# Four passes written out instead of looped, and 48 small products left out, in a two-layer encoder on one core

## The chip, the core and the metric

The kernel runs on 1 core of one Trainium2 chip. The metric is the device time of that core in microseconds (us). Its engines are TensorE (PE in the profile, with PEld for its weight loads), VectorE (DVE), ScalarE (ACT), GpSimd (POOL) and SyncE (SP). Each has its own instruction stream, and they meet only at semaphores. SyncE issues nearly all DMA transfers.

## The reference

x is 2048 rows by 1024 columns, float32. Layer 0 is retention with 4 heads (query and key width 256, value width 512) and a SiLU gate, then a layer norm; layer 1 is sliding-window attention with 16 heads on shared keys and values, again gated and normed. What matters here is the recurrence of layer 0, which the reference writes for chunks of 64 rows:

```python
def step(state, inp):
    qn, kn, vn = inp
    cross = jnp.einsum('bhcd,bhde->bhce', qn, state) * xi
    state = state * g_chunk + jnp.einsum('bhcd,bhce->bhde', kn * zeta, vn)
    return state, cross

init = jnp.zeros((bsz, RET_HEADS, RET_QK_DIM, RET_V_DIM), jnp.float32)
_, cross = lax.scan(step, init, ...)
r = inner + cross
```

The state begins at zero, so the first chunk's `cross` is zero, and the state made after the last chunk is read by nobody.

## The kernel before

**Four passes.** The 2048 rows are worked in NS = 4 blocks of SB = 512 rows. Each engine runs `Fori(0, NS) as s`, a hardware loop with its counter in a register (lines 408, 692, 780, 1078 and 1277). Whatever depends on `s` is reckoned on the engine: `Signal.at(s, n)` gives the value that a semaphore must reach as a multiple of `s` plus a constant, so most waits compare with a register that an instruction before them fills.

**Inside a pass.** All large products are split in three (`mm3`, lines 469 to 471): hi x hi, hi x lo and lo x hi, each 128x128 stationary with 512 columns moving. A pass is a list of 92 weight pairs (`PAIRS`), p = 0 to 91, grouped in 21 blocks: for each retention head a "qk", a "v" and a "g" block, then two of "ro", one "kv", and two each of "q", "gate" and "so"; a block has 4 pairs, one of "ro" 8. A pair is 24 matmuls (`slice_products`). Its weights come by `load_pair` on SyncE into one of 2 stage buffers, are rounded to w_hi by ScalarE (`make_hi`, line 728) and split to w_lo by VectorE (`make_lo`, line 904), three pairs ahead of use (AHEAD = 3, a ring of 4). `load_pair(s, p)` waits until `make_lo` of pair p - 1 has freed its stage buffer, so the three engines form a chain: VectorE's w_lo, SyncE's load, ScalarE's w_hi, VectorE's w_lo.

**Retention.** A tile is 128 rows, so a pass has 4 tiles t of each head h. During the "g" block of a head, TensorE runs `score(s, h, t)` and `retain(s, h, t)` after a pair. `retain` has 15 matmuls: 3 of the scores with the values (bank 5), 6 of the queries with the state (also bank 5, tiles qr and st), and 6 of the keys with the values, the state increment (banks 6 and 7, tile kk). VectorE adds the increment to `state` (line 1112), ScalarE and VectorE split the state for the next tile (lines 764 and 898).

**The seam between two passes.** A pass ends with a layer norm on VectorE, ScalarE and POOL, and with `split_x(s, 3)`: the last quarter of the next pass's input is rounded by ScalarE (line 755) and split by VectorE (line 930). TensorE has by then begun the next pass's first block and needs that quarter for its last pair, p = 3. SyncE stores the 4 output tiles (line 381) and then turns to `load_pair(s, 3)` of the next pass. At the top of the loop ScalarE goes on with `make_hi(s, 1)`, VectorE with `make_lo(s, 1)`. When the first block is done, ScalarE and VectorE empty its 4 banks into qrT and krT (lines 733 and 910), ScalarE only after `make_hi(s, 3)` and a rounding of the state, VectorE only after `make_lo(s, 3)` and the state's low part. The "v" block needs these banks one after another.

Of the kernel before, what the change touches and what calls it, by code (L numbers as in the profile page):

```python
# [31 lines left out]
NS = SEQ // SB  # L32
NT = SB // P
# [119 lines left out]
def build(nc, a):  # L153
    with ExitStack() as ctx:
# [53 lines left out]
        att_hi = sb("att_hi", [P, 2, P], F32R)  # L208
        att_lo = sb("att_lo", [P, 2, P], F32R)
# [58 lines left out]
        dstate_full = counted("dstate_full", 32)  # L268
# [84 lines left out]
        def _(sp):  # L353
# [51 lines left out]
                             bass.AP(a["swa_sinks"].tensor, 2 * j, [[0, CHUNK], [4, KVH], [1, 2]]))\  # L405
                    .then_inc(const_loaded, 16)

            with sp.Fori(0, NS) as s:
                for p in range(NP):
                    if p >= EARLY:  # L410
                        load_pair(s, p)
# [54 lines left out]
        def _(pe):  # L466
            def mm3(dst, lhs, rhs, start, stop):

                nc.tensor.matmul(dst, lhs[0], rhs[0], start=start, stop=False)  # L469
                nc.tensor.matmul(dst, lhs[0], rhs[1], start=False, stop=False)  # L470
                return nc.tensor.matmul(dst, lhs[1], rhs[0], start=False, stop=stop)  # L471
# [150 lines left out]
            def retain(s, h, t):  # L622

                ts = slice(t * P, (t + 1) * P)
                n = 4 * h + t
                if t == 0:
                    pe.wait_ge(acc_emptied["d"].sem, acc_emptied["d"].at(s, emptied(3 * h + 1, 3)[1]))
                    pe.wait_ge(q_split.sem, q_split.at(s, h + 1))
                pe.wait_ge(ret_ready.sem, ret_ready.at(s, n + 1))
                pe.wait_ge(r_normed.sem, r_normed.at(s, n))  # L630

                pe.wait_ge(state_split.sem, state_split.at(s, n + 1))
                values = (v_hi[:, t, :], v_lo[:, t, :])
                mm3(bank[5][:], (att_hi[:, t % 2, :], att_lo[:, t % 2, :]), values, True, False)
                for d in range(2):
                    mm = mm3(bank[5][:], (qr_hi[:, d, ts], qr_lo[:, d, ts]), (st_hi[:, d, :], st_lo[:, d, :]),
                             False, d == 1)
                mm.then_inc(r_full.sem, 1)
                for d in range(2):
                    ds = slice(d * P, (d + 1) * P)  # L640
                    mm3(bank[6 + d][:], (kk_hi[:, t % 2, ds], kk_lo[:, t % 2, ds]), values,
                        True, True).then_inc(dstate_full.sem, 1)
# [46 lines left out]
            nc.tensor.matmul(bank[7][0:HEADS, 0:NREL], table[:], onehot[:], start=True, stop=True)\  # L689
                .then_inc(bias_made, 1)  # L690

            with pe.Fori(0, NS) as s:
                for p in range(NP):
                    if p == RO1_END - 1:
                        last_pairs(s, 13, lambda: turn_x1(s, 0))
                    if p == SO1_END - 1:
                        last_pairs(s, 20)
                    if p in (RO1_END - 1, RO1_END, SO1_END - 1, SO1_END):
                        continue
                    if PAIRS[p][1] == "kv":  # L700
                        if PAIRS[p][3] == 0:
                            kv_block(s)
                        continue
                    for i in range(2):
                        slice_products(s, p, i)
                        h, j = divmod(p, HEAD_SLOTS)
                        if i == 1 and h < RH and j >= V_END:

                            if j > V_END:
                                retain(s, h, j - V_END - 1)  # L710
                            if j < G_END:
                                score(s, h, j - V_END)
                        if i == 1 and 1 <= h <= RH and j < NT:
                            turn_r(s, h - 1, j)
                        for k in range(STEPS):
                            if step_place(k) == (p, i):
                                attend(s, k)
# [3 lines left out]
        def _(act):  # L721
# [55 lines left out]
                make_hi(-1, NP - AHEAD + w)  # L777
            act.wait_ge(init_done, 5)

            with act.Fori(0, NS) as s:  # L780
                for p in range(NP):
                    if p not in (0, RO1_END, RO1_END + 1, SO1_END) and first_step(p) is None:
                        make_hi(s, p)
# [17 lines left out]
                    if h < RH and j > V_END:  # L801
                        t = j - V_END - 1
# [79 lines left out]
        def _(dve):  # L882
# [192 lines left out]
            nc.vector.tensor_copy(brow[:], bank[7][0:HEADS, 0:NREL]).then_inc(bias_copied, 1)  # L1075
            dve.wait_ge(const_loaded, 64)

            with dve.Fori(0, NS) as s:
                chain[:] = [s, 0]
                for p in range(NP):  # L1080
                    if p not in (0, RO1_END, RO1_END + 1, SO1_END) and first_step(p) is None:
# [19 lines left out]
                    if h < RH and j >= V_END:  # L1101
                        t = j - V_END - 1
                        if t >= 0:
                            n = 4 * h + t
                            dve.wait_ge(r_full.sem, r_full.at(s, n + 1))
                            link(nc.vector.bn_stats(stats[:, t, 0, :], bank[5][:]))  # L1106
                            variance(s, n, t, stats[:, t, 0:1, :])
                            for d in range(2):

                                dve.wait_ge(dstate_full.sem, dstate_full.at(s, 2 * n + d + 1))  # L1110
                                dve.wait_ge(state_ready.sem, state_ready.at(s, 2 * n + d - 1))
                                nc.vector.scalar_tensor_tensor(  # L1112
                                    out=state[:, h, d, :], in0=state[:, h, d, :], scalar=STATE_DECAY[h],
                                    in1=bank[6 + d][:], op0=ALU.mult, op1=ALU.add).then_inc(state_ready.sem, 1)
                            minus_mean(s, n, t)
# [86 lines left out]
        def _(pool):  # L1202
# [71 lines left out]
            pool.wait_ge(const_loaded, 64)  # L1274
            pool.wait_ge(bias_moved, 16 * 9)

            with pool.Fori(0, NS) as s:
                chain[:] = [s, 0]
                for p in range(NP):
                    h, j = divmod(p, HEAD_SLOTS)  # L1280
# [77 lines left out]
```

## Time and profile before

| | |
|---|---|
| three runs | 2574.91, 2575.03, 2576.13 us; median 2575.03 |
| profiled execution | time and span 2576.1 us, clock 0.988 of full speed |
| TensorE | 96% of the span busy, 12034 matmuls |
| VectorE | 62%, 2389 instructions |
| ScalarE | 34%, 1121 instructions |
| GpSimd | 21%, 424 instructions |
| DMA | 242.91 MB, mean 94 GB/s |

"Busy" counts the time in which an instruction of the engine was running. Matmuls overlap, so a matmul is shown as lasting longer than the distance to the next. Time in which the engine stood still is put beside the instruction that came after it, with the work that released it; "issue" there means that the profile shows nothing that it waited for.

### The profile page before, as it was taken

The page shows a single profiled execution, that of the slowest core. Times are in us where ns is not written, and L with a number is a line of the kernel's source. Part 1 is how long each engine was busy: PE and PEld are TensorE (multiplying, and loading weights), DVE is VectorE, ACT ScalarE, POOL GpSimd, SP SyncE. Part 2 cuts the span into 40 slices and gives each one's busy share as a digit, 9 for nine tenths or more (in the row PEclk, how much of TensorE's full clock was granted, in tenths as well). Part 3 has the DMA queues.
Part 4 walks back from the last instruction along what each step waited for, and adds up shares of the span by engine and source line. Part 5 has one row for each costly group of instructions (what it writes and reads, how often), then busy time and mean ns, then how long its engine had stood idle before and what let it go on. Part 6 is the DMA issues. An engine that isn't in the chain of part 4 may idle for free.

```text
span 2576.1 us, 34173 instructions
## 1 busy us (share of the span) xinstructions
PE 2482.4 (96%) x12034; PEld 2024.6 (79%) x12034; DVE 1607.3 (62%) x2389; ACT 868.0 (34%) x1121; POOL 548.3 (21%) x424
## 2 busy tenths in 40 slices
PE   7999999999899999999999999999998999999996
PEld 6888887778788888787778888878777888887775
DVE  6576644486766664548676576454867656645577
ACT  3323322344333333235433333223533333222352
POOL 2122311121421231102133122120212322212022
PEclk9999999999999999999999999999999999999998
DMA  5222223323322233331332222324133222242423
GB/s 170 74 66 82 81 87 127 115 66 115 116 66 74 74 90 98 115 108 56 116 115 67 81 74 90 112 93 123 50 116 115 82 73 67 84 137 69 121 74 131
DMA packets 137794, 242.91 MB, mean 94 GB/s; under 512 B 9424, under 2 KB 44768, under 8 KB 137616
## 3 DMA queue, kind: packets, MB, share of 16 engines
q1 hardware_dynamic: 137104, 239.25, 29.8%
q8 instruction: 106, 1.74, 0.3%
q0 software_dynamic: 512, 1.34, 0.3%
q14 instruction: 72, 0.59, 0.1%
HBM read 227.18 MB, written 9.18 MB: 92 GB/s over the span
## 4 chain that ended last, share of the span: by engine, by line
PE 59%; issue 23%; DVE 7%; DMA 4%; POOL 3%; ACT 3%; SPq 0%; DVEq 0%; POOLq 0%; ACTq 0%
PE acc L469 15%; PE acc L470 15%; PE acc L471 15%; DMA stage<-ret_w_in 3%; PE bank L471 3%; PE bank L469 3%; PE bank L470 3%; ACT w_hi L728 2%; DVE w_lo L904 2%; DVE qrT L345 1%; PE bank L531 1%; PE bank L661 1%; POOL z L1255 1%; DMA gb<-ln_bias 1%; DVE qrT L343 1%
## 5 line engine op out<-in xcount | busy, mean ns | idle before, releaser
L904 DVE TENSOR_TENSOR w_lo<-stage,w_hi 128x1024 fp32r<-128x1024 f32 x372 | 471.6, 1270 | 425.2 <-ACT w_hi L728 419.0
L469 PE MATMUL acc<-w_hi,actT_hi 128*128 128x512 f32 (+1 forms) x1408 | 551.3, 392 | 43.1 <-ACT qrT L733 13.9
L728 ACT ACTIVATE w_hi<-stage 128x1024 fp32r<-128x1024 f32 x372 | 391.5, 1054 | 473.5 <-PE acc L471 372.2
L470 PE MATMUL acc<-w_lo,actT_hi 128*128 128x512 f32 (+1 forms) x1408 | 540.8, 384 | 0.0
L471 PE MATMUL acc<-w_hi,actT_lo 128*128 128x512 f32 (+1 forms) x1408 | 540.8, 384 | 0.0
L469 PE MATMUL acc<-actT_hi,w_hi 128*128 128x512 f32 x1088 | 441.5, 406 | 15.6 <-DVE actT_lo L930 9.5
L470 PE MATMUL acc<-actT_lo,w_hi 128*128 128x512 f32 x1088 | 429.0, 394 | 0.0
L471 PE MATMUL acc<-actT_hi,w_lo 128*128 128x512 f32 x1088 | 427.2, 393 | 0.0
L469 PEld LDWEIGHTS acc<-w_hi,actT_hi 128*128 128x128 f32 x1408 | 269.6, 191 | 102.1 <-ACT qrT L733 15.6
L1220 POOL TENSOR_TENSOR rstd<-ve,half 128x1 f32<-128x1 f32 x96 | 63.2, 658 | 1265.7 <-DVE ve L945 1265.7
L471 PEld LDWEIGHTS acc<-w_hi,actT_lo 128*128 128x128 f32 x1408 | 269.3, 191 | 51.4
L470 PEld LDWEIGHTS acc<-w_lo,actT_hi 128*128 128x128 f32 x1408 | 269.9, 192 | 48.8
L469 PEld LDWEIGHTS acc<-actT_hi,w_hi 128*128 128x128 f32 x1088 | 206.1, 189 | 72.1 <-issue 14.7
L471 PEld LDWEIGHTS acc<-actT_hi,w_lo 128*128 128x128 f32 x1088 | 206.1, 189 | 45.9
L470 PEld LDWEIGHTS acc<-actT_lo,w_hi 128*128 128x128 f32 x1088 | 206.5, 190 | 37.9
L469 PE MATMUL acc<-w_hi,rT_hi 128*128 128x512 f32 x512 | 201.3, 393 | 0.0
L471 PE MATMUL acc<-w_hi,rT_lo 128*128 128x512 f32 x512 | 199.7, 390 | 0.0
L470 PE MATMUL acc<-w_lo,rT_hi 128*128 128x512 f32 x512 | 199.5, 390 | 0.0
L764 ACT ACTIVATE st_hi<-state 128x1024 fp32r<-128x1024 f32 x64 | 67.7, 1058 | 370.1 <-DVE state L1112 370.1
L1294 POOL TENSOR_TENSOR pr<-pr,rinv 128x512 f32<-128x512 f32 x64 | 66.6, 1041 | 426.7 <-DVE rinv L1061 426.7
L1106 DVE BATCH_NORM_STATS2 stats<-bank 128x6 f32<-128x512 f32 x64 | 44.8, 699 | 172.7 <-PE bank L471 172.7
L918 DVE TENSOR_TENSOR rT_lo<-bank,rT_hi 128x512 fp32r<-128x512 f32 x64 | 44.3, 692 | 159.3 <-ACT rT_hi L737 159.3
(128 smaller groups left out, 3278.8 us busy)
## 6 DMA issues: line engine op xcount, KB each, us to landing
stage<-ret_w_in SPq DMA_DIRECT2D x130, 512.0 KB, 3.7
stage<-ret_w_in SPq DMA_DIRECT2D x136, 256.0 KB, 2.9
stage<-ret_w_out SPq DMA_DIRECT2D x64, 512.0 KB, 3.9
stage<-swa_w_in SPq DMA_DIRECT2D x64, 512.0 KB, 3.8
stage<-swa_w_out SPq DMA_DIRECT2D x32, 512.0 KB, 4.1
xbuf<-x_turned SPq DMA_DIRECT2D x20, 512.0 KB, 5.2
z<-x_pad SPq DMA_DIRECT2D x16, 512.0 KB, 4.9
stage<-swa_w_kv SPq DMA_DIRECT2D x16, 512.0 KB, 3.4
```

The source lines that it names most:

```text
L343: link(eng.tensor_tensor(x[:, 1, :], x[:, 1, :], cos, ALU.mult))
L345: link(eng.tensor_tensor(x[:, 1, :], x[:, 1, :], tmp0, ALU.add))
L469: nc.tensor.matmul(dst, lhs[0], rhs[0], start=start, stop=False)
L470: nc.tensor.matmul(dst, lhs[0], rhs[1], start=False, stop=False)
L471: return nc.tensor.matmul(dst, lhs[1], rhs[0], start=False, stop=stop)
L728: nc.scalar.activation(w_hi[:, q % RING], stage[:, q % STAGES], ACT.Copy).then_inc(w_hi_made.sem, 1)
L764: nc.scalar.activation(st_hi[:], state[:, h], ACT.Copy).then_inc(state_hi_made.sem, 1)
L904: nc.vector.tensor_tensor(w_lo[:, q % RING], stage[:, q % STAGES], w_hi[:, q % RING].bitcast(F32), ALU.subtract).then_inc(w_split.sem, 1)
L918: nc.vector.tensor_tensor(lo, b[:].rearrange("p (e n) -> p e n", e=4), hi.bitcast(F32), ALU.subtract).then_inc(turned_lo.sem, 1)
L1106: link(nc.vector.bn_stats(stats[:, t, 0, :], bank[5][:]))
L1220: nc.gpsimd.tensor_tensor(rstd[:, i:i + 1], ve[:, i:i + 1], half[:], ALU.pow).then_inc(rstd_ready.sem, 1)
L1294: nc.gpsimd.tensor_tensor(pr[:, u % 3, :, 0:BAND], pr[:, u % 3, :, 0:BAND], rinv[:, u % 2, :].unsqueeze(2).to_broadcast([P, 4, BAND]), ALU ...
```

## The change

All five hardware loops become Python loops: the program holds the four passes one after another, `s` is a number when the program is built, and waits compare with constants. On TensorE, `retain` leaves out the 6 query-by-state matmuls where s = 0 and t = 0 (all 4 heads), and the 6 increment matmuls where s = 3 and t = 3 (all 4 heads); VectorE leaves out the two additions to `state` there, 8 in all. The semaphores that these instructions raised are raised by the engines directly.

```diff
--- before.py
+++ after.py
@@ -405,7 +405,7 @@
                              bass.AP(a["swa_sinks"].tensor, 2 * j, [[0, CHUNK], [4, KVH], [1, 2]]))\
                     .then_inc(const_loaded, 16)
 
-            with sp.Fori(0, NS) as s:
+            for s in range(NS):
                 for p in range(NP):
                     if p >= EARLY:
                         load_pair(s, p)
@@ -623,6 +623,7 @@
 
                 ts = slice(t * P, (t + 1) * P)
                 n = 4 * h + t
+                first, last = (s, t) == (0, 0), (s, t) == (NS - 1, NT - 1)
                 if t == 0:
                     pe.wait_ge(acc_emptied["d"].sem, acc_emptied["d"].at(s, emptied(3 * h + 1, 3)[1]))
                     pe.wait_ge(q_split.sem, q_split.at(s, h + 1))
@@ -631,11 +632,14 @@
 
                 pe.wait_ge(state_split.sem, state_split.at(s, n + 1))
                 values = (v_hi[:, t, :], v_lo[:, t, :])
-                mm3(bank[5][:], (att_hi[:, t % 2, :], att_lo[:, t % 2, :]), values, True, False)
-                for d in range(2):
+                mm = mm3(bank[5][:], (att_hi[:, t % 2, :], att_lo[:, t % 2, :]), values, True, first)
+                for d in range(2 * (not first)):
                     mm = mm3(bank[5][:], (qr_hi[:, d, ts], qr_lo[:, d, ts]), (st_hi[:, d, :], st_lo[:, d, :]),
                              False, d == 1)
                 mm.then_inc(r_full.sem, 1)
+                if last:
+                    pe.sem_inc(dstate_full.sem, 2)
+                    return
                 for d in range(2):
                     ds = slice(d * P, (d + 1) * P)
                     mm3(bank[6 + d][:], (kk_hi[:, t % 2, ds], kk_lo[:, t % 2, ds]), values,
@@ -689,7 +693,7 @@
             nc.tensor.matmul(bank[7][0:HEADS, 0:NREL], table[:], onehot[:], start=True, stop=True)\
                 .then_inc(bias_made, 1)
 
-            with pe.Fori(0, NS) as s:
+            for s in range(NS):
                 for p in range(NP):
                     if p == RO1_END - 1:
                         last_pairs(s, 13, lambda: turn_x1(s, 0))
@@ -777,7 +781,7 @@
                 make_hi(-1, NP - AHEAD + w)
             act.wait_ge(init_done, 5)
 
-            with act.Fori(0, NS) as s:
+            for s in range(NS):
                 for p in range(NP):
                     if p not in (0, RO1_END, RO1_END + 1, SO1_END) and first_step(p) is None:
                         make_hi(s, p)
@@ -1075,7 +1079,7 @@
             nc.vector.tensor_copy(brow[:], bank[7][0:HEADS, 0:NREL]).then_inc(bias_copied, 1)
             dve.wait_ge(const_loaded, 64)
 
-            with dve.Fori(0, NS) as s:
+            for s in range(NS):
                 chain[:] = [s, 0]
                 for p in range(NP):
                     if p not in (0, RO1_END, RO1_END + 1, SO1_END) and first_step(p) is None:
@@ -1109,6 +1113,9 @@
 
                                 dve.wait_ge(dstate_full.sem, dstate_full.at(s, 2 * n + d + 1))
                                 dve.wait_ge(state_ready.sem, state_ready.at(s, 2 * n + d - 1))
+                                if (s, t) == (NS - 1, NT - 1):
+                                    dve.sem_inc(state_ready.sem, 1)
+                                    continue
                                 nc.vector.scalar_tensor_tensor(
                                     out=state[:, h, d, :], in0=state[:, h, d, :], scalar=STATE_DECAY[h],
                                     in1=bank[6 + d][:], op0=ALU.mult, op1=ALU.add).then_inc(state_ready.sem, 1)
@@ -1274,7 +1281,7 @@
             pool.wait_ge(const_loaded, 64)
             pool.wait_ge(bias_moved, 16 * 9)
 
-            with pool.Fori(0, NS) as s:
+            for s in range(NS):
                 chain[:] = [s, 0]
                 for p in range(NP):
                     h, j = divmod(p, HEAD_SLOTS)
```

## Rows read from the trace of the kernel before

**Rows 1.** The profile's first part: engine, busy time, share of span, instructions.

```profile
span 2576.1 us, 34173 instructions
PE 2482.4 (96%) x12034; PEld 2024.6 (79%) x12034; DVE 1607.3 (62%) x2389; ACT 868.0 (34%) x1121; POOL 548.3 (21%) x424
```

**Rows 2.** TensorE in order of time, first retention tile: start us, us, instruction.

```profile
71.11 0.39 PE L469 MATMUL bank<-v_hi,att_hi 128*128 128x512 f32 x1
...
74.51 0.38 PE L616 MATMUL bank<-ident,krT 128*128 128x128 f32 x2
```

**Rows 3.** ScalarE in order of time, seam of passes 0 and 1.

```profile
661.68 1.05 ACT L755 ACTIVATE actT_hi<-xbuf 128x1024 fp32r<-128x1024 f32 x1
666.06 1.28 ACT L728 ACT_TABLE_LOAD   x1 [3.34 <-issue]
667.36 2.00 ACT L728 ACTIVATE w_hi<-stage 128x1024 fp32r<-128x1024 f32 x2
673.49 1.06 ACT L728 ACTIVATE w_hi<-stage 128x1024 fp32r<-128x1024 f32 x1 [4.13 <-DMA stage<-ret_w_in]
```

**Rows 4.** VectorE in order of time: its waits at the first and the third seam.

```profile
663.86 2.28 DVE L930 TENSOR_TENSOR actT_lo<-xbuf,actT_hi 128x1024 fp32r<-128x1024 f32 x1
668.45 2.36 DVE L904 TENSOR_TENSOR w_lo<-stage,w_hi 128x1024 fp32r<-128x1024 f32 x2 [2.31 <-ACT w_hi L728]
...
1940.45 2.36 DVE L904 TENSOR_TENSOR w_lo<-stage,w_hi 128x1024 fp32r<-128x1024 f32 x2 [2.24 <-ACT w_hi L728]
```

**Rows 5.** The chain of waits, at the start and at the first seam: start us, us, what.

```profile
31.84 5.91 DMA stage<-ret_w_in
...
669.70 3.69 DMA stage<-ret_w_in
...
673.41 0.04 ACTq L727
673.45 0.04 issue
```

**Rows 6.** TensorE in order of time: what it waited for at the three seams.

```profile
666.19 0.50 PE L469 MATMUL acc<-actT_hi,w_hi 128*128 128x512 f32 x1 [3.16 <-DVE actT_lo L930]
...
676.03 0.50 PE L469 MATMUL acc<-w_hi,actT_hi 128*128 128x512 f32 x1 [2.50 <-ACT qrT L733]
...
1314.35 0.50 PE L469 MATMUL acc<-w_hi,actT_hi 128*128 128x512 f32 x1 [0.61 <-DVE qrT L910]
...
1948.00 0.80 PE L469 MATMUL acc<-w_hi,actT_hi 128*128 128x512 f32 x1 [3.99 <-ACT qrT L733]
```

**Rows 7.** Stretches around the first seam: window, us, engines' busy time, clock, DMA share.

```profile
666.00:668.00 2.00, 1.81 (x6) 1.49 (x7) 0.14 (x1) 1.92 (x2) 0.00 (x0) 0.76 0.68 266
668.00:670.00 2.00, 2.00 (x6) 1.51 (x6) 1.55 (x2) 1.36 (x2) 0.00 (x0) 0.50 0.01 4
```

**Rows 8.** TensorE in order of time, slow stretch behind the first seam's bank wait.

```profile
677.60 0.80 PE L469 MATMUL acc<-w_hi,actT_hi 128*128 128x512 f32 x1 [0.60 <-DVE qrT L910]
...
680.33 0.58 PE L469 MATMUL acc<-w_hi,actT_hi 128*128 128x512 f32 x1
```

**Rows 9.** Instruction fetches by DMA, 33 to 669, 1941 to 2576, and 664 to 665 us.

```profile
q8 instruction: 26, 0.43, 0.3%
...
q8 instruction: 25, 0.41, 0.3%
...
q14 instruction: 1, 0.01, 1.9%
```

**Rows 10.** Weight loads' longest waits: who for whom, us in total, times, longest.

```profile
PEld bank L661 <- issue: 22.7, 64, 0.4
```

**Rows 11.** VectorE and POOL in order of time, in the first layer norm.

```profile
441.25 0.16 DVE L949 SCALAR_TENSOR_TENSOR nmr<-mv,rstd 128x1 f32<-128x1 f32 x1 [0.44 <-POOL rstd L1220]
...
440.23 0.99 POOL L1220 TENSOR_TENSOR rstd<-ve,half 128x1 f32<-128x1 f32 x1 [76.38 <-DVE ve L945]
```

## The prediction, as it was put on record

> **What bounds the kernel now.** I read the page's first part first: TensorE is busy for 2482.4 of 2576.1 us [rows 1]. The reader is to see that no other engine comes near, so the question is what TensorE does and what it waits for. The timeline of TensorE says at which rate it works: from the first product of a retention tile at 71.11 us to the transpose behind the fifteenth at 74.51 us lie 3.40 us, 0.227 us for each, although a record says 0.39 [rows 2]. At that rate it runs nearly everywhere, so work taken from it is worth its full time unless it then waits for something. Last I went to the places where it does wait. The largest that repeat lie at the three seams between passes [rows 6]: 3.16 us for VectorE's split of the input, and then, before the "v" block, 2.50 us at the first seam and 3.99 us at the third for the banks that ScalarE and VectorE empty.
>
> Why are they late? At the end of a pass ScalarE rounds its input quarter until 662.73 us (661.68 + 1.05), then does nothing for 3.34 us which the view puts down to nothing at all ("issue"), and loads its function table for 1.28 us; only then comes the first w_hi, at 667.36 [rows 3]. VectorE stands idle for it: 2.31 us at the first seam, 2.24 at the third [rows 4] and 2.29 at the second by a row like them. SyncE's load leaves when that w_lo is done, at 669.70; it lands 3.69 us later, ScalarE makes w_hi (1.06 us) and only afterwards empties the bank [rows 5, 3]. So a delay at the loop's top is handed on step by step to TensorE's wait at 676.03 [rows 6]. The fetches of instructions explain the silence: one is seen between 664 and 665 us, in the middle of ScalarE's idle time [rows 9].
>
> **The change part by part.** The sum is made against the profiled execution, 2576.1 us, which is 1.1 above the median of the three runs.
>
> *The products left out.* 4 heads x 6 matmuls in the first tile and 4 x 6 in the last: 48 x 0.227 = 10.9 us of TensorE. What comes behind them is timed from TensorE's own progress: the state increment follows the same 6 products earlier, and VectorE, ScalarE and the weight stream start from its semaphores. In the tile itself the next wait has room: the next state product comes only after another pair of 24 matmuls, 24 x 0.227 = 5.4 us, and VectorE is busy for 62% [rows 1]. In the last tile the engines that empty the "g" banks still have the other 9 products as cover. I take all 10.9. VectorE's 8 additions were not on the path: 0.
>
> *The seam.* Written out, there is no jump, and ScalarE can start w_hi at 662.8 us. Even if it still loads its table (1.28 us) it is done at 665.2, before VectorE ends its split at 666.14 [rows 3, 4]. So VectorE becomes what is late next, and the step gains just VectorE's idle time: 2.31 + 2.29 + 2.24 = 6.84 us, taken as 6.8. Does the gain reach TensorE? The load would leave at 667.4 and, after 3.69 us, land at 671.1; w_hi is done at 672.2, the state's rounding at 673.2, the first bank at 673.7 where TensorE by its own progress would be ready at 673.4; VectorE's bank would be free at 675.3 instead of 677.6. At the second seam TensorE ran slower, but it too waited for the second bank, until 1314.35 [rows 6]; 2.3 us earlier is 1312.0, and TensorE's own progress reaches it at 1311.9. So each seam gives its 2.3 us in full, and no more, because the wait for the split of the input (3.16 us) stays. Both bounds: 0, if something else is late by as much, and 3 x 2.4 = 7.2.
>
> The Trainium skill ("Runtime: NRT & Kernel Launch", section "Instruction fetch mechanics") says that a taken jump to code outside the two pages held makes the engine fetch the target before it goes on; by that rule this idle time vanishes too, and the trace agrees, with a fetch inside the 3.34 us.
>
> *TensorE's clock.* After the wait at 666.19 the granted clock fell: 0.76 and then 0.50 of full speed, that is 1.2 instead of 2.4 GHz, in the next 4 us [rows 7]. At that level the matmuls of a stretch stand 0.43 us apart, as those from 677.60 to 680.33 do (8 of them) [rows 8]. Against 0.227 I count 1.40 + 1.55 us lost at the first seam, 2.77 at the second, 2.85 at the third. The parts that lie behind the bank wait (1.55, and 2.2 of the 2.85) could go when the wait becomes shorter, 3.7 us at most; the parts before it are hidden by the chain in any case. A new slow stretch at the second seam would cost 2.8. Between these I take half of what can go: 2.0.
>
> *The waits.* 1161 register instructions a pass go, which I count in the kernel's program text. On the path they are nearly free: POOL's rstd ends at 441.22 and VectorE's dependent instruction starts at 441.25 [rows 11]. A wait of ScalarE that has long been met takes 0.04 us and 0.04 around it, between the load's landing and w_hi [rows 5]. Some 10 waits of TensorE a pass, each behind about 4 such handovers, give 160; at 0.04 us each that bounds the gain at 6.4 us. Below it is 0. The handover of 0.03 us is the nearest row to most of them, so I take 0.5.
>
> *The longer program.* Would more code cost more fetching? The larger queue fetches 26 blocks in pass 0 and 25 in pass 3, and 27 in each of those between [rows 9]. The loop's code is already brought in anew every time, and without the register instructions there is less of it. Cost 0. The transfers for data are the same ones.
>
> *The first pass's start and the end.* TensorE's 5.97 us wait at 40 us hangs on constants that arrive for VectorE, which the change leaves; the last stores likewise. 0. ScalarE's table loads, 4 at the loop's top, disappear or not at no price, as above.
>
> Sum: 10.9 + 6.8 + 2.0 + 0.5 = 20.2 us. 2576.1 - 20.2 = 2555.9 for the profiled execution, 2554.8 for the median; I say 2555.
>
> **The rivals.**
>
> *A, the forecast*, 0.66; its own range is 2551 to 2559, from the clock's +2.8 and -3.7 and some of the waits.
>
> *B, the seam keeps its length.* Something other than the jump holds ScalarE for 3.3 us, or the jump was only cheap cover for another engine: SyncE, whose loop top can't be seen because it waits for VectorE anyway. For it: "issue" is a name for not knowing. Against it: the idle time is 3.3 us three times out of three, just where the loop turns, and a fetch lies in it. Then only the products count: 2576.1 - 10.9 = 2565.2. Chance 0.10.
>
> The Trainium skill ("Advanced Engine Details and Errata", section "Control Flow Timing") prices a jump at about 51 ns and a compare with jump at 108 ns. If that were the whole price of a seam, the sum would be 10.9 + 3 x 0.16 + 0.5 = 11.9 us, and the time 2564.2, which is rival B's; the 3.34 us of the trace speak against it.
>
> *C, the waits are worth much more.* The weight loads of the attention scores begin 0.35 us after the one before ended, 64 times, 22.7 us in all, and the profile names no cause [rows 10]. If TensorE's stream of register instructions and waits is the cause, it would run smoother: the scores begin 0.32 us after the product before instead of 0.23 in the timeline, 64 x 0.09 = 5.8 us, and half of the 6.4 us above comes too: 9 us more than A, 2547. Against it: the idle is the same whether one wait or five stand ahead, so it looks like the change to a 64-row shape. Chance 0.13.
>
> *D, the straight program is slower.* One mechanism: TensorE now stops at each block of code that it fetches, as ScalarE does at the loop's top. It has some 104 blocks (26 a pass). At ScalarE's 3.3 us each that would be 343 us, 2576.1 - 20.2 + 343 = 2899; it decides from (20.2 + 5.2) / 104 = 0.24 us a block. Against it: the loop's body fetches as often, and TensorE's matmuls stay 0.227 us apart across them. Chance 0.03.
>
> *E, the earlier load is slower.* The four output stores keep the DMA engines at 0.68 until 668 us, and they are at 0.01 afterwards [rows 7]. The load that left at 669.70 had them for itself; leaving at 667.4 it meets the tail. A weight load at the start, among other transfers, took 5.91 us where this one took 3.69 [rows 5]; 2.2 us at each seam would eat the seam's gain and leave 2555.9 + 6.6 = 2562.5. Chance 0.05, since a transfer starts to move only well after its issue. The last 0.03 is for no change at all: some wait that gives the products' time back in the first and last pass.
>
> **How the numbers follow.** About 0.2%, 5.2 us, is what a measurement can tell here from no change: faster is below 2570. A, B, C and E are all faster: 0.94, and I leave 0.03 each for the same and for slower. 8 times in 10 the time should lie between C's 2547 and E's 2562; B's 0.10, D and the last case lie above.
>
> **What would show it.** In the timeline of ScalarE the 3.3 us before w_hi at each seam is gone, and VectorE's w_lo follows its split within 0.2 us. SyncE's load leaves 2.3 us earlier against the end of VectorE's split and lands in 3.7 us (5.9 if E). TensorE's wait for the banks shrinks from 2.50 and 3.99 us by that much. Matmul records fall by 48 from 12034, all in tile bank. From the "v" block of one pass to its attention steps nothing changes for passes 1 and 2; if a pass is shorter there by 2 us or more, it is C. The prediction is wrong if the first pass is not 5.4 us shorter, which would mean that VectorE or the weights were about to bind; or if gaps in TensorE appear in mid-block together with a fetch.

## The result, and the profile after

| | kernel before | changed kernel |
|---|---|---|
| time, median (lowest to highest) | 2575.58 us (2574.91 to 2576.38) | 2562.46 us (2562.13 to 2563.65) |
| ratio to the kernel before | | 0.9948 [0.9934, 0.9962] |
| same kernel, second chip series | 2576.93 | 2560.68, ratio 0.9933 [0.9919, 0.9946] |
| same kernel, third chip series | 2577.83 | 2561.34, ratio 0.9936 [0.9924, 0.9949] |

It is faster, by 13.1 us (0.5%) in the first series and by 16.2 and 16.5 in the two later ones, where 20.2 was forecast. The first time lies 0.5 us above the upper end of the range, 2562, the other two inside it; all three lie outside the 2551 to 2559 that the forecast gave its own mechanism. Some executions of two kernels below ran at a much lower granted clock (2 of 11 with all products kept, 2 of 6 of the last kernel), and every time here is the median of the others.

The profiled executions span 2576.1 us before and 2561.9 after, 14.2 apart. A span is not a time: in all runs that list both, the time is about 1.8 us longer. By that the profiled execution before took about 2577.9 us (an estimate), 2.9 above the median that the prediction subtracts from and not 1.1. There is one profile of the kernel before, and each comparison of profiles below rests on it.

The first part of the page after answers to [rows 1]:

```profile
span 2561.9 us, 30304 instructions
PE 2471.6 (96%) x11986; PEld 2016.7 (79%) x11986; DVE 1600.9 (62%) x2381; ACT 859.9 (34%) x1114; POOL 549.8 (21%) x424
```

48 matmuls and 8 additions are gone, and with them 7 instructions of ScalarE, which are loads of its function table. In order of time, the first retention tile answers to [rows 2]:

```profile
71.59 0.39 PE L469 MATMUL bank<-v_hi,att_hi 128*128 128x512 f32 x1
...
73.63 0.38 PE L616 MATMUL bank<-ident,krT 128*128 128x128 f32 x2
```

2.04 us where it was 3.40: 1.36 less for 6 matmuls, 0.227 each. The seam of passes 0 and 1 on ScalarE answers to [rows 3], on VectorE to [rows 4]:

```profile
657.16 1.04 ACT L759 ACTIVATE actT_hi<-xbuf 128x1024 fp32r<-128x1024 f32 x1
658.12 1.98 ACT L732 ACTIVATE w_hi<-stage 128x1024 fp32r<-128x1024 f32 x2
666.71 1.06 ACT L732 ACTIVATE w_hi<-stage 128x1024 fp32r<-128x1024 f32 x1 [6.61 <-DMA stage<-ret_w_in]
```

```profile
659.36 2.29 DVE L934 TENSOR_TENSOR actT_lo<-xbuf,actT_hi 128x1024 fp32r<-128x1024 f32 x1
661.57 2.35 DVE L908 TENSOR_TENSOR w_lo<-stage,w_hi 128x1024 fp32r<-128x1024 f32 x2
```

The 3.34 us of silence and the table load are both gone; w_hi follows the rounding of the input at once, VectorE goes from the split to w_lo without a pause. What TensorE waits for around that seam, against [rows 6]:

```profile
661.79 0.77 PE L469 MATMUL acc<-actT_hi,w_hi 128*128 128x512 f32 x1 [3.27 <-DVE actT_lo L934]
...
694.14 0.47 PE L469 MATMUL acc<-w_hi,actT_hi 128*128 128x512 f32 x1 [1.28 <-DVE v_lo L1103]
```

The wait for the banks (2.50 us at this seam, 3.99 at the third) isn't shorter, in this profile it is gone at all three; in each of the two later ones 0.5 to 0.9 us of it is left at two seams. In its place a wait stands that the prediction doesn't speak of: 32 us later, at the end of the "v" block, for v_lo. The sums over the whole execution, by what TensorE waited for (us in total, times, longest), before:

```profile
PE acc L469 <- DVE v_lo L1099: 10.8, 13, 1.1
```

and after:

```profile
PE acc L469 <- DVE v_lo L1103: 14.6, 15, 1.3
```

3.8 us more. The two later profiles of the same kernel show 15.6 and 16.6 us, 4.8 and 5.8 more.

To see where time is won and given back, I took four moments of TensorE in each pass from the trace in order of time: the end of its work ahead of the wait for the input's split, the first transposition of krT (head 0 has then left its "v" block, but for the last pair), the first transposition of z (all four heads done), and the start of the last matmul. The table has the change of each stretch's length, in us. Its last column compares two other kernels, of which below.

```
stretch                            before to changed:            twins with
                                first   second   third profile   v first
start to head 0, pass 0         +0.5      0.0    +0.3            -1.7
heads, pass 0 (24 products)     -5.35    -4.92   -4.94           -5.44
attention and output, pass 0    +0.4     +0.3    +0.4            -0.9
seam 1                          -3.73    -3.57   -3.82           -2.21
heads, pass 1                   +1.73    +1.76   +2.33            0.00
attention and output, pass 1    +0.2     -0.9    -2.0            +1.3
seam 2                          -2.25    -2.30   -2.17           -3.52
heads, pass 2                   +0.19    +0.73   +0.98            0.00
attention and output, pass 2    +1.5     -0.9    +0.2            -1.0
seam 3                          -4.31    -4.15   -4.30           -1.59
heads, pass 3 (24 products)     -3.71    -3.64   -3.55           -5.44
attention and output, pass 3    +0.4     +0.2    +0.4            -0.9
sum                            -14.5    -17.5   -16.3           -21.4
```

The seams give 10.0 to 10.3 us in sum, more than the 8.8 that the prediction counted for seam and clock. But in the heads behind them the sum is 3.7, 4.8 and 5.7 us short of the products' 10.9, and that is just what the wait for v_lo grew by: 3.8, 4.8 and 5.8.

The first transposition of krT stands just ahead of head 0's wait for v_lo, so the row of the seams ends before that wait. Behind it comes the first matmul of the "g" block. At the first seam of the kernel before it had no wait, at the second it had one:

```profile
700.86 0.48 PE L469 MATMUL acc<-w_hi,actT_hi 128*128 128x512 f32 x1
...
1337.54 0.51 PE L469 MATMUL acc<-w_hi,actT_hi 128*128 128x512 f32 x1 [1.14 <-DVE v_lo L1099]
```

and after, at the second:

```profile
1328.99 0.47 PE L469 MATMUL acc<-w_hi,actT_hi 128*128 128x512 f32 x1 [1.15 <-DVE v_lo L1103]
```

Counted to this matmul, the three seams give 2.2, 2.3 and 2.7 us, 7.2 in sum (6.7 and 6.6 in the later profiles). The rest of the shortfall, 0.6, 1.5 and 2.0 us, lies in the heads behind it.

The three profiles of one kernel differ by up to 3 us, and most of that lies in attention. The windows (us, busy time of PE, PEld, DVE, ACT, POOL, then granted clock, DMA share, GB/s) show why. In the first profile, in pass 2:

```profile
1720.00:1722.00 2.00, 2.00 (x12) 2.00 (x11) 1.97 (x4) 0.00 (x0) 0.00 (x0) 0.50 0.59 209
1722.00:1724.00 2.00, 2.00 (x11) 2.00 (x11) 1.64 (x5) 0.00 (x0) 0.88 (x1) 0.50 0.17 61
```

In the second, of the same kernel, in the same block:

```profile
1720.00:1722.00 2.00, 2.00 (x19) 2.00 (x18) 1.93 (x4) 0.00 (x0) 0.00 (x0) 1.00 0.75 256
```

The block follows a wait of 2.86 us in both; in one TensorE ran on at 1.2 GHz, in the other at 2.4. Such a difference says nothing about the change.

### The profile page after: what moved, and what is told of

It is laid out like the page before. It is cut to its first block, busy times and chain, and to the rows that moved or that the text cites. A ratio compares the mean times of both kernels' runs of the same rounds, so it can differ in the third digit from the quotient of the medians.

```text
span 2561.9 us, 30304 instructions
## 1 busy us (share of the span) xinstructions
PE 2471.6 (96%) x11986; PEld 2016.7 (79%) x11986; DVE 1600.9 (62%) x2381; ACT 859.9 (34%) x1114; POOL 549.8 (21%) x424
## 4 chain that ended last, share of the span: by engine, by line
PE 63%; DVE 15%; issue 14%; DMA 4%; ACT 2%; POOL 1%; SPq 0%; DVEq 0%; ACTq 0%
PE acc L469 16%; PE acc L470 16%; PE acc L471 16%; DMA stage<-ret_w_in 3%; DVE w_lo L908 3%; PE bank L471 3%; PE bank L470 3%; PE bank L469 3%; PE bank L665 2%; DVE qrT L345 2%; ACT w_hi L732 1%; PE bank L674 1%; PE bank L531 1%; PE bank L684 1%; DVE sg L340 1%
## 5 line engine op out<-in xcount | busy, mean ns | idle before, releaser
L469 PE MATMUL acc<-w_hi,actT_hi 128*128 128x512 f32 (+1 forms) x1408 | 548.2, 389 | 38.3 <-DVE v_lo L1103 14.6
L469 PE MATMUL acc<-actT_hi,w_hi 128*128 128x512 f32 x1088 | 443.0, 407 | 16.5 <-DVE actT_lo L934 9.8
```

## The experiments

All compute the same result. Each is compared with the kernel before of its own series: 2577.89 us for the first four, 2576.93 for the next four, 2577.83 for the last four.

**Were the products worth their time?** (all 48 products and 8 additions kept)

```diff
-                first, last = (s, t) == (0, 0), (s, t) == (NS - 1, NT - 1)
+                first, last = False, False
```

> The changed kernel written out as it is, but with all 48 products and the 8 additions to the state kept, as in the kernel before; it computes the same result. Theory: the products were worth their full time on TensorE (8 steps of 1.36 us), so this runs 10.9 us longer than the changed kernel, 2573.3 us, and the loops' removal alone is worth only about 2 to 3 us against the kernel before. Rival: the freed time of the last tile or the first was partly absorbed by a wait, and the removal of the loops is worth the rest: then it lies at 2568 us or below. In the trace the bank tile has 12034 matmuls again, and the wait for v_lo in each head stays.

Measured: 2572.14 us, ratio 0.9978 [0.9968, 0.9987], 5.7 us faster than before. The changed kernel's ratios lie 0.0030 to 0.0045 lower, 8 to 11.5 us. In the profiles the heads of pass 0 and of pass 3 are 5.2 and 4.2 us longer than in the changed kernel's second profile: in pass 0 the products count nearly in full, in pass 3 the longer wait for v_lo takes back over 1 us. So the theory holds, with some of the rival's absorption in it. Without the products, the loops' removal alone is worth 5.7 us here, where the seam had promised 6.8 and the expectation only 2 to 3. Its profile shows the give-back with no product left out: up to the first transposition of krT the seams give 8.8 us, and the heads are 3.3 us longer than before.

**Was it ScalarE's jump?** (ScalarE alone keeps its loop)

```diff
-            for s in range(NS):
+            with act.Fori(0, NS) as s:
```

> The changed kernel, but ScalarE alone keeps its hardware loop; same result. Theory: the whole silence at the seam was ScalarE's jump and the table load behind it, so 3.3 us of idle before the first w_hi comes back on ScalarE, VectorE stands idle about 2.3 us for it, and TensorE's wait for the banks ahead of the v block returns at each of the three seams: 3 x (2.3 to 2.5) = 6.9 to 7.4 us, 2569.5 us in all, less what ScalarE's waits on their own gain back (under 1 us). Rival: another engine's jump (VectorE's or SyncE's) was as long and as late, or the wait for v_lo in head 0 had the slack: then the time stays within 2 us of 2562.5.

Measured: 2569.07 us, ratio 0.9966 [0.9953, 0.9979]. It ran beside no changed kernel, so it was run again in the third series:

> The changed kernel with ScalarE's hardware loop kept, once more, now beside the changed kernel on the same chip. Theory: 2.2 to 2.4 us at each of three seams, 6.6 to 7.2 us, less up to 1 us for a slow stretch or a v_lo wait hidden by it: 5.5 to 7 us above the changed kernel. Rival: at most 3 us above it, the rest being scatter between chips.

Measured: 2567.81 us, ratio 0.9962 [0.9949, 0.9975], 6.5 us above the changed kernel of its series (2561.34), as the theory has it. On ScalarE the old picture is back, row for row:

```profile
657.37 1.04 ACT L759 ACTIVATE actT_hi<-xbuf 128x1024 fp32r<-128x1024 f32 x1
661.68 1.28 ACT L732 ACT_TABLE_LOAD   x1 [3.27 <-issue]
662.98 2.01 ACT L732 ACTIVATE w_hi<-stage 128x1024 fp32r<-128x1024 f32 x2
```

and on VectorE its wait for w_hi:

```profile
664.07 2.36 DVE L908 TENSOR_TENSOR w_lo<-stage,w_hi 128x1024 fp32r<-128x1024 f32 x2 [2.24 <-ACT w_hi L732]
```

ScalarE's loop accounts for nearly all of the seam: TensorE waits 4.21 us for the banks at the first seam there, and of the 10.3 us that the seams gave, 0.7 are left in this profile. The silence is 3.27 us at the first two seams and 2.08 at the third. The Trainium skill ("Runtime: NRT & Kernel Launch", section "Instruction fetch mechanics") says that a taken jump whose target lies outside the two pages held waits for a fetch of that page. The trace agrees: one block of instructions is fetched between 659 and 661 us, inside the silence. That the fetch is its cause, and not another part of the loop's turn, no run here separates.

**And SyncE's?** (SyncE alone keeps its loop, the same edit with `sp`)

> The changed kernel, but SyncE alone keeps its hardware loop; same result. Theory: SyncE's jump takes as long as ScalarE's, 3.3 us from the last of the four output stores; in the kernel before it was over by the time VectorE's w_lo let the next load go, now it is not: the load at the seam leaves about 1.5 us later, which reaches TensorE at each of three seams, 3 to 5 us in all over the changed kernel. Rival: SyncE's jump costs well under 1 us, or is hidden by the wait for w_lo: within 1 us of the changed kernel.

Measured: 2562.39 us, ratio 0.9939 [0.9926, 0.9953], 1.7 us over the changed kernel, with intervals that overlap almost fully; the rival's "within 1 us" is missed by less than the scatter. The profile decides it. In order of time, SyncE:

```profile
654.22 6.41 SPq L381 DMA_DIRECT2D out<-z  x4
662.43 10.23 SPq L360 DMA_DIRECT2D stage<-ret_w_in  x4
```

The last store is issued by 660.63 and the load leaves at 662.43, as soon as VectorE's w_lo is done (661.19 + 1.2). The jump therefore takes less than 1.8 us, if anything, and costs nothing: every stretch of that profile agrees with the changed kernel's second one within 0.3 us. The theory that a jump costs each engine 3.3 us is wrong.

**Is it the order of the waits?** Written out, waits that follow each other directly in the program reach their instruction in the opposite order from the source: ahead of the "g" block's first matmul the program has acc_emptied, then w_split, where the source has w_split first. In the kernel before, a register instruction stood between them. TensorE starts 0.14 us after v_lo's end in the changed kernel, 0.04 before. The chain of waits, before:

```profile
1336.81 0.69 DVE v_lo L1099
1337.50 0.04 issue
1337.54 0.51 PE acc L469
```

and after:

```profile
1328.24 0.61 DVE v_lo L1103
1328.86 0.14 issue
1328.99 0.47 PE acc L469
```

Two ways to mend it, by an empty instruction between waits:

```diff
+        def wait(eng, sem, v):
+            if behind[0] == nc.n_instructions:
+                eng.nop(nofuse=True)
+            eng.wait_ge(sem, v)
+            behind[0] = nc.n_instructions
...
-                        pe.wait_ge(acc_emptied[who].sem, acc_emptied[who].at(s, n))
+                        wait(pe, acc_emptied[who].sem, acc_emptied[who].at(s, n))
```

> The changed kernel with an empty instruction between any two waits that stand directly behind each other on TensorE, VectorE, ScalarE and GpSimd, so that the order of the waits stays that of the source and the last of them to be met stands on the instruction that needs it; same result. Theory: instructions that wait for several semaphores start 0.10 to 0.14 us after the last release in the changed kernel instead of 0.04 to 0.05 before, some 10 times a pass on TensorE's path and as often in the chain of VectorE and ScalarE that feeds it; put apart, the latencies return to 0.04 to 0.05 and the time falls by 2 to 3 us, to 2560 us. Rival 1: the latencies are those of straight code and not of the order: no change, 2562.5. Rival 2: the added instructions cost their own time on TensorE, several hundred of them at 0.01 to 0.04 us: 2565 or more.

and by turning the source's order:

```diff
+                    bank_free(0)
...
-                    pe.wait_ge(w_split.sem, w_split.at(s, p + 1 - AHEAD))
...
+                    pe.wait_ge(w_split.sem, w_split.at(s, p + 1 - AHEAD))
```

> The changed kernel with the order of some waits turned in the source, nothing added: on TensorE the wait for the first freed bank stands ahead of the one for the weights, on ScalarE's w_hi the one for TensorE's products ahead of the load, and at qrT and sg the one for the products first; same result. Written out, waits that stand directly behind each other end up on their instruction in the opposite order, so this puts the one that comes last in time on the instruction itself. Theory: the start after the release falls back from 0.10 to 0.14 us to 0.04 to 0.05 at these places, without the price of added instructions on VectorE; with 16 waits for v_lo at 0.09 us (1.4 us) and as much again elsewhere, 2 to 3 us below the changed kernel. Rival: the latency is hidden or moves to the next wait of TensorE: within 0.5 us of it.

Measured: apart 2562.81 us, ratio 0.9941 [0.9928, 0.9953], with no changed kernel in its series; turned 2562.72 us, ratio 0.9938 [0.9924, 0.9951], beside 2560.68 for the changed kernel of its series. The changed kernel's three ratios lie between 0.9933 and 0.9948. With the waits turned the handover is back at 0.04:

```profile
1327.78 0.61 DVE v_lo L1110
1328.39 0.04 issue
1328.43 0.50 PE acc L469
```

and the time isn't shorter. So the mechanism is real and my price for it was not: the sum of the waits for v_lo falls from 15.6 to 14.8 us, and one slow stretch more or less outweighs that. The 2 to 3 us of the theory are not seen in either run; a gain under 1 us would not be.

The reference runs of the two later series:

> The changed kernel as it is, on the same chip as the three kernels that are compared with it here. Both theories: 2562.5 us within the scatter of the runs, 13 to 15 us under the kernel before of the same chip; each of the other three is read against this run.

Measured: 2560.68 us, ratio 0.9933 [0.9919, 0.9946].

> The changed kernel as it is, on the chip of the three runs beside it, to read them against. Both theories: 13 to 16.5 us under the kernel before of the same chip, 2560 to 2563 us.

Measured: 2561.34 us, ratio 0.9936 [0.9924, 0.9949].

**Does the wait for v_lo swallow what the seam gives?** First the wait is taken out of the changed kernel, by order alone: at p = V_END of each head, v_hi and v_lo ahead of the pair's w_hi and w_lo.

```diff
-                    if p not in (0, RO1_END, RO1_END + 1, SO1_END) and first_step(p) is None:
+                    h, j = divmod(p, HEAD_SLOTS)
+                    v_first = h < RH and j == V_END
+                    if p not in (0, RO1_END, RO1_END + 1, SO1_END) and first_step(p) is None and not v_first:
                         make_lo(s, p)
-                    h, j = divmod(p, HEAD_SLOTS)
...
                                                     ALU.subtract).then_inc(acc_emptied["d"].sem, 1)
+                        make_lo(s, p)
```

> The changed kernel with one exchange in each head: at the first pair of the retention scores ScalarE makes v_hi ahead of the pair's w_hi, and VectorE makes v_lo ahead of the pair's w_lo; same result. Theory: TensorE's wait for v_lo (0.75 to 1.35 us in each head, 16 in all, about 14 us) is set by VectorE's chain, which works off a weight split that TensorE does not need before three pairs later; with v_lo first the wait is gone and the time falls by 10 to 14 us, to about 2550 us. Rival: the ring of weights has no slack there, so that the wait turns up at the next w_lo instead, and the time stays within 3 us of 2562.5.

Measured: 2543.24 us, ratio 0.9866 [0.9851, 0.9880], 34.7 us under the kernel before, 18 to 21.5 more than the changed kernel's 13.1 to 16.5: more than the 10 to 14 expected. The wait for v_lo is in no row of TensorE any more. The heads are 18.1 us shorter than in the changed kernel's first profile, and not only the 14.6 of its waits, because a wait costs more than its idle time shows: where 1.28 us of idle time are recorded, the "g" block starts 1.89 us after the score's products (at 692.25 and 694.14), and 0.36 us without the wait (688.48 and 688.84), 1.53 us for 1.28. Then the same exchange in the kernel before, loops and products kept:

> The kernel before, hardware loops and all 48 products kept, with the same exchange as in the run with v_hi and v_lo ahead of the weights; same result. It asks whether the wait for v_lo swallowed part of what the change gives. Theory: written out, TensorE reaches the end of the v block of head 0 earlier at each seam and waits for v_lo there (1.15 to 1.35 us where the kernel before waited 0, 1.14 and 0), and slow stretches saved at the seam are lost there too; without that wait the whole forecast of about 19 to 20 us shows between this kernel and its written-out twin (2543.3 us): 2562.5 to 2563.5. Rival: nothing was swallowed, the change is worth 13 to 16 us in either order: 2556.5 to 2559.5 us.

Measured: 2564.03 us, ratio 0.9947 [0.9934, 0.9960]. Between these twins the change is worth 20.8 us (2564.03 - 2543.24; the kernels before of the two series agree to 0.1 us), against 13.1 to 16.5 in the old order. The theory said 19 to 20, the rival 13 to 16. The twins ran in different series, and the intervals of their ratios leave about 5 us on either side of 20.8, so the times alone don't decide; the stretches do. First transposition of krT and of z in pass 1, loops kept:

```profile
698.50 0.38 PE L616 MATMUL bank<-ident,krT 128*128 128x128 f32 x2
...
1075.20 0.49 PE L531 MATMUL bank<-ident,z 128*128 128x128 f32 x3
```

and written out:

```profile
688.26 0.38 PE L616 MATMUL bank<-ident,krT 128*128 128x128 f32 x2
...
1064.96 0.60 PE L531 MATMUL bank<-ident,z 128*128 128x128 f32 x4
```

376.70 us in both: nothing is given back. In the table's last column the heads of passes 1 and 2 read 0.00, and those of passes 0 and 3 read 5.44, the 24 products at 0.227 us to the hundredth. That shows that what the heads gave back is the wait for v_lo. It doesn't show that the whole forecast had been hidden behind it: the seams give 7.3 us between the twins, about what they give in the old order when counted to the "g" block, and 3.2 of the 21.4 us lie in the start and in attention, for which the forecast has no term. That the twins' 20.8 comes so near the forecast's 20.2 is in that part luck.

With both, v first and the waits turned:

> The run with v_hi and v_lo ahead of the weights (2543.2 us in the first series) and the turned waits together; same result. Theory: with the wait for v_lo gone, what the order of waits is worth is what is left of it at TensorE's other waits, 0.5 to 1.5 us: 2542 us against the first series. Rival: the turned waits make the weights earlier at the seams too, where the chain of VectorE and the load still binds: 3 us, 2540. In the trace no wait for v_lo remains.

Measured: 2543.44 us, ratio 0.9869 [0.9853, 0.9885]. The turned waits bring nothing here either.

**What binds the seam now?** Two more moves on top of v first: the input's last quarter is split ahead of the norm's last tiles, and the first block's banks are emptied ahead of the split of pair 3.

```diff
                     make_lo(s, NP)
+                    split_x(s, 3)
                     begin(3)
...
                     scale(3)
-                    split_x(s, 3)
...
                         empty(s, 3 * h, 3, krT[:, 1, :])
+                        if h == 0:
+                            make_lo(s, p)
```

(and the same on ScalarE; on both engines pair 3 is left out at its old place)

> The run with v_hi and v_lo ahead of the weights, and two more moves of order at the seam: the last quarter of the next pass's input is rounded and split right after the pair before it, ahead of the layer norm's last tiles, and ScalarE and VectorE empty the first block's banks ahead of the split of pair 3; same result. Theory: the seam is bound by VectorE's and ScalarE's order of work and not by their amount: TensorE's wait for the split (3.2 us) goes at three seams, the slow stretch behind it with it or hidden, and 3 to 5 us of each seam reach the end: 9 to 15 us under 2543.3, 2530 us. Rival: the amount of VectorE's work binds there, the wait comes back ahead of the v block or of pair 4's weights: within 3 us of 2543.

Measured: 2524.62 us, ratio 0.9795 [0.9781, 0.9809], 53.2 us under the kernel before and 18.6 more than v first alone, where 9 to 15 were expected. In the profiles, 20.3 us apart, 6.2 lie ahead of head 0 of pass 0, where the same order holds, 16.8 between the heads of one pass and of the next, and 2.6 are given back elsewhere. Order was the bound, not the amount of work. TensorE's rows at the first seam show one wait:

```profile
657.07 0.50 PE L469 MATMUL acc<-w_hi,actT_hi 128*128 128x512 f32 x1 [1.09 <-DVE qrT L918]
```

and the clock (the figure after the five engines) stays at 2.4 GHz there:

```profile
655.00:657.00 2.00, 0.97 (x5) 0.47 (x3) 2.00 (x4) 0.25 (x1) 0.00 (x0) 1.00 0.91 264
657.00:659.00 2.00, 1.93 (x8) 1.61 (x9) 0.61 (x2) 0.67 (x1) 1.26 (x1) 1.00 0.85 288
```

## Why the change gave less than forecast

The changed kernel against the forecast, term by term.

*The products, 10.9:* right. A tile is 1.36 us shorter, and the twins show 5.44 + 5.44.

*The seam, 6.8, in its mechanism:* right at every step it names. ScalarE's silence goes (and comes back with its loop alone), its table load doesn't return, VectorE becomes what is late, and w_lo starts 0.1 us before the split's record ends. SyncE's load leaves 1.15 us after the end of VectorE's split (662.80 against 659.36 + 2.29) instead of 3.56, which is 2.4 earlier, and lands after 3.88 us instead of 3.69.

The seam's size, 6.8, is right too, where the chain of VectorE decides it: counted from the start of TensorE's wait for the split, VectorE is done with v_lo in head 0 2.1, 2.4 and 2.0 us earlier, and the first matmul of the "g" block 2.2, 2.3 and 2.7.

*The step that failed* is the clock's 2.0 us ("I take half of what can go") on top of "So each seam gives its 2.3 us in full". That step lets whatever TensorE saves beyond VectorE's 2.3 us reach the end, and names no wait behind the banks. I followed the gain up to the first two banks of the "v" block, where it does arrive, with the clock's part: 10.3 us in three seams. I didn't follow it to TensorE's next wait, where 3.1 of them go and 7.2 are left (3.3 and 3.7 go in the later profiles): with the clock's part the forecast had 8.8. Behind the seam VectorE is the chain. The chain of waits after the change, in order of time:

```profile
672.48 1.78 DVE sg L340
...
682.78 3.31 DVE qrT L347
686.09 1.15 DVE w_lo L908
687.25 3.80 DMA stage<-ret_w_in
691.08 1.07 ACT w_hi L732
692.17 1.23 DVE w_lo L908
693.39 0.61 DVE v_lo L1103
694.01 0.14 issue
694.14 0.47 PE acc L469
```

From the end of the bank's emptying to v_lo stands work of VectorE, ScalarE and one load, none of it TensorE's. Before, TensorE came late enough in passes 1 and 3 that this chain was done (no wait for v_lo in head 0), because it had waited for the banks and run slowly behind that; made 3.7 to 4.3 us earlier, it arrives first and waits 1.28 and 1.35 us. In pass 2 it waited already, and there the 2.3 us of the seam pass through whole (1.14 us of wait before, 1.15 after; 1.3 in the later profiles), since VectorE's chain moved by as much.

In every later head it waited already too, 0.72 to 0.93 us, and there up to 0.25 us more comes on top (0.4 in the later profiles). This second part, 0.6 to 2.0 us in all, is not the seams' gain: with ScalarE's loop kept the seams give 0.6 us to the "g" block, and the heads behind it are 2.6 us longer all the same. Its cause stays open. The slower handover, 0.1 us in each of these waits, can be a part of it, but with the waits turned the later heads still wait 0.89 to 1.13 us. The prediction had looked at the largest waits that repeat at the seams, and not at the smaller one that stands in nearly every head, 10.8 us in 13 times; that row was there to be read. Its sign "From the "v" block of one pass to its attention steps nothing changes for passes 1 and 2" failed with it: the heads are 1.7 to 2.3 us longer in pass 1, 0.2 to 1.0 in pass 2.

In sum, against 10.9 + 6.8 + 2.0 + 0.5 = 20.2: the first profile has 10.9 + 7.2 - 0.6 - 2.9 = 14.6, the second 10.9 + 6.7 - 1.5 + 1.4 = 17.5, the third 10.9 + 6.6 - 2.0 + 0.8 = 16.3, where the last figure is the start and attention, which scatter from one profile to the next. In the first profile that scatter (2.9) is more of the miss than the wait for v_lo (8.8 - 7.2 + 0.6 = 2.2); in the second and third, where the wait costs 3.6 and 4.2, it hides a part of it.

*The clock, 2.0:* at most 0.4 us of it reaches the "g" block (7.2, 6.7 and 6.6 us against the seam's own 6.8), and the picture was wrong too. Slow stretches don't go with the bank wait. At the first seam they now follow the 3.27 us wait for the split; windows as in [rows 7]:

```profile
662.00:664.00 2.00, 2.00 (x5) 1.58 (x6) 1.92 (x2) 0.00 (x0) 0.00 (x0) 0.50 0.49 168
664.00:666.00 2.00, 2.00 (x6) 1.55 (x5) 0.00 (x0) 0.00 (x0) 0.00 (x0) 0.50 0.82 264
```

13 matmuls stand 0.43 us apart, 2.7 us lost at each seam and 8.2 in all, after 8.6 before. Nor does it matter much: the second profile of the same kernel loses only 1.40 at the first seam, waits 0.93 for the banks instead, and passes on to head 0 within 0.1 us of the first (692.06 against 692.03). Only where the wait itself went, in the last experiment, did the slow stretches at the seams go too.

*The waits, 0.5:* no gain is seen. Register instructions went, and at the waits for v_lo, where two waits meet one instruction, the handover grew from 0.04 to 0.14 us; put right, it changed nothing that can be measured.

*The start, 0:* 0 to 0.5 us longer in the three profiles.

The rivals: B falls with the rows of ScalarE. E fell although its 2562.5 us is nearly the first median: the load landed in 3.88 us, not in 5.9, so the number was met by another cause. C falls: the weight loads' wait at the scores is as it was (22.8 us in 64, [rows 10]), and the heads of passes 1 and 2 became longer, not shorter. D falls: the only new gaps put down to "issue", 1.1 us once a pass, were a wait of 1.1 us for actT_lo before, and the larger instruction queue fetched 95 blocks instead of 106. What should have been a rival is the last case, "some wait that gives the time back", which had 0.03 and no place; its place was v_lo.

Open is how the scatter between executions falls out, 2 to 3 us by where TensorE's clock is low in attention; no run here steers it.

## What to carry to other kernels

Follow a gain to the next wait of the engine that should profit, and to the one after it, and ask of each whether its releaser hangs on that engine's own progress or on another chain. A small wait that stands in every block is a sign that the other chain is already the bound there; what the engine alone wins ahead of it is lost in it, and what moves the other chain too goes through. In the written-out kernel, removing that wait by order alone, and then those at the seam, was each worth more (18 us and up) than the whole change; in the kernel before, the first of the two is worth 13.8.

## What was not expected of the hardware

- The turn of the loop cost ScalarE 3.3 us and then a table load of 1.28 us at each of three seams (with the other loops written out, 3.27 twice and 2.08 at the third), and SyncE less than 1.8 us, all hidden.
- When several waits meet one instruction, it matters which of them comes last in time: TensorE started 0.14 us after the release instead of 0.04. It was not to be seen in the time.
- The same kernel ran one block at 1.2 GHz in one execution and at 2.4 in the next, behind the same wait of 2.86 us: 1 to 2 us of difference that no edit had made.
